# Three turned banks per attention couple, and the first layer of the short keys in full words

**Trace summary.** One profiled execution on the slowest core, in us unless ns is written; L12 is line 12 of the kernel. 1 busy time (PEld: TensorE's weight loads), 2 busy tenths in 40 slices (PEclk: granted clock), 3 DMA queues, 4 the chain that ended last, 5 costly groups with the idle time before them and its releaser, 6 DMA issues. The chain is left out here.

```text
span 2105.3 us, 30291 instructions
## 1 busy us (share of the span) xinstructions
PE 2071.7 (98%) x10254; PEld 1675.1 (80%) x10254; DVE 991.9 (47%) x1731; ACT 585.7 (28%) x1178; POOL 1297.0 (62%) x858
## 2 busy tenths in 40 slices
PE   8999999999999999999999999999999999999997
PEld 6888768788888887899888888888864488888886
DVE  4452464655551055556355554326366535555311
ACT  3211343422220054313242222000247632222100
POOL 6666637866667668433656666766755566666663
PEclk9999999999999999999999999999999999999998
DMA  5323373333233343211133333333410032333332
GB/s 178 98 90 98 89 107 112 100 100 99 91 110 109 101 142 101 61 61 41 61 93 97 100 95 95 110 100 95 165 51 2 3 99 90 100 92 97 100 110 70
DMA packets 55365, 195.25 MB, mean 93 GB/s; under 512 B 5971, under 2 KB 6163, under 8 KB 55028
## 3 DMA queue, kind: packets, MB, share of 16 engines
q1 hardware_dynamic: 50544, 181.95, 27.4%
q10 hardware_dynamic: 4740, 12.20, 2.9%
HBM read 188.10 MB, written 6.03 MB: 92 GB/s over the span
## 5 line engine op out<-in xcount | busy, mean ns | idle before, releaser
L716 POOL TENSOR_TENSOR wlo<-wraw,whi 128x1024 fp32r<-128x1024 f32 x338 | 817.6, 2419 | 28.2
L714 POOL TENSOR_SCALAR whi<-wraw 128x1024 fp32r<-128x1024 f32 x338 | 358.1, 1059 | 643.4 <-PE acc L833 606.8
L833 PE MATMUL acc<-xhi,whi 128*128 128x512 f32 x1776 | 697.9, 393 | 12.4 <-POOL wlo L727 9.5
L836 PE MATMUL acc<-xhi,wlo 128*128 128x512 f32 x1776 | 692.7, 390 | 0.0
L837 PE MATMUL acc<-xlo,whi 128*128 128x512 f32 x1776 | 692.5, 390 | 0.0
L833 PEld LDWEIGHTS acc<-xhi,whi 128*128 128x128 f32 x1776 | 334.3, 188 | 88.1 <-issue 13.1
L837 PEld LDWEIGHTS acc<-xlo,whi 128*128 128x128 f32 x1776 | 334.4, 188 | 70.5
L836 PEld LDWEIGHTS acc<-xhi,wlo 128*128 128x128 f32 x1776 | 334.5, 188 | 68.3 <-issue 0.2
L833 PE MATMUL acc<-fhi,whi 128*128 128x512 f32 x528 | 205.4, 389 | 0.0
L836 PE MATMUL acc<-fhi,wlo 128*128 128x512 f32 x528 | 205.4, 389 | 0.0
L837 PE MATMUL acc<-flo,whi 128*128 128x512 f32 x528 | 205.4, 389 | 0.0
(11 more groups left out here) (389 smaller groups left out, 2481.3 us busy)
## 6 DMA issues: line engine op xcount, KB each, us to landing
wraw<-in_weights SPq DMA_DIRECT2D x339, 512.0 KB, 3.5
distances<-vr ACTq DMA_DIRECT2D x1, 3840.0 KB
toep<-distances ACTq DMA_DIRECT2D x4, 768.0 KB, 7.7
h<-in_x_t SPq DMA_DIRECT2D x4, 512.0 KB, 7.8
mem<-in_mem_t ACTq DMA_DIRECT2D x2, 1024.0 KB, 14.4
out_t<-h SPq DMA_DIRECT2D x8, 256.0 KB, 2.2
dmf<-in_sums ACTq DMA_DIRECT2D x1, 576.0 KB, 5.0
p_f<-in_p_t ACTq DMA_DIRECT2D x1, 512.0 KB, 3.5
```

Of the source, the lines that this page charges most:

```text
L714: nc.gpsimd.tensor_scalar(whi[:, j, :], wraw[:, j % RAW, :], 1.0, 1.0, ALU.mult, ALU.mult).then_inc(sem["w_hi"], 1)
L716: nc.gpsimd.tensor_tensor(wlo[:, j, :], wraw[:, j % RAW, :], plain(whi[:, j, :]), ALU.subtract).then_inc(sem["w_split"], 1)
L833: m = nc.tensor.matmul(o, a_hi, b_hi, start=start, stop=False)
L836: nc.tensor.matmul(o, a_lo, b_hi, start=False, stop=False)
```

**Starting point.**

- median of 3 runs: 2106.66 us (2105.91 to 2108.47)
- profiled execution: 2107.14 us, span 2105.3 us
- TensorE busy: 2071.7 us, 98%
- GpSimd busy: 1297.0 us, 62%
- VectorE busy: 991.9 us, 47%
- ScalarE busy: 585.7 us, 28%

**Reference program.**

```python
def compress(t, j):                     # NC = 31 windows of 32 tokens, stride 16
    blocks = t[:, :, win] + cmp_pos[j]
    flat = blocks.reshape(B, G, NC, CMP_BLOCK * Dh)                 # 32 x 64 = 2048
    return jax.nn.silu(flat @ cmp_w1[j] + cmp_b1[j]) @ cmp_w2[j] + cmp_b2[j]
...
s_c = einsum(q, kc) + bias;  p_c = masked_softmax(s_c, d_c >= 0);  o_c = p_c @ vc
...                                     # selected (all blocks at this length) and window attention
o = gate0 * o_c + gate1 * o_s + gate2 * o_w
```

**Modification.** Three things are changed. In the causal couples, the blocks of the second and fourth block column are transposed into one bank, so a head has banks of 4, 4 and 2 blocks; the value products keep their parts, and VectorE's writing of a couple's output is tied to the last round instead of the last turn. The first layer of the short keys multiplies unsplit float32 weights and windows: its four weight units leave the ring, and are loaded by one transfer that ScalarE issues, and the windows are split no more. The compressed turns 0 and 1 come one projection later, the last compressed scores come after all projections, and VectorE works on them later.

```diff
+    w1 = put("w1", [P, 4, UNIT], 70 * KB)
+    zw = [put(f"zw{j}", [P, LP, NG * NCMP], (54 + 8 * j) * KB) for j in range(2)]
...
-        turns = [[dict(v=v(b), src=[offs[i] + b * P for i in range(b, TT)]) for b in range(TT)]
-                 for q, k, bias, v in heads]
+        turns = [[[dict(v=v(b), src=[offs[i] + b * P for i in range(b, TT)]) for b in together]
+                  for together in ((0,), (1, 3), (2,))] for q, k, bias, v in heads]
...
+        def hidden(j):
+            nonlocal t
+            open_tile(t)
+            for k in range(LP):
+                m = nc.tensor.matmul(bank(t, NG * NCMP), w1[:, 2 * j + k // 8, k % 8 * P:(k % 8 + 1) * P], zw[j][:, k, :],
+                                     start=k == 0, stop=k == LP - 1)
+            m.then_inc(sem["acc_ready"], 1)
+            t += 1
...
-                o, (c0, c1) = pvs[pairs_done % 2], place(c, k)
-                for e in range(2):
-                    m = nc.tensor.matmul(o[e * 64:e * 64 + 64, S - (c1 - c0):S], c["turns"][e][k]["v"], pts[:, e, c0:c1],
...
+                o, (c0, _) = pvs[pairs_done % 2], place(c, k)
+                for part in range(len(c["turns"][0][k])):
+                    size = P * len(c["turns"][0][k][part]["src"])
+                    for e in range(2):
+                        m = nc.tensor.matmul(o[e * 64:e * 64 + 64, S - size:S], c["turns"][e][k][part]["v"],
+                                             pts[:, e, c0:c0 + size], start=c["opens"] and k == 0,
...
+                    c0 += size
...
-        pe.wait_ge(sem["x_ready"], xs + 2)
-        xs += 2
         spread(xhi, xlo)
         xs += KD
+        pe.wait_ge(sem["zw_ready"], 2)
+        pe.wait_ge(sem["in_w1"], 16)
         for j in range(2):
-            stationary(zhi[j], zlo[j], LP, 1, n=NG * NCMP)
+            hidden(j)
...
         compressed_scores(1)
+        stationary(xhi, xlo, KD, 1)
         compressed_turn(0)
         stationary(xhi, xlo, KD, 1)
         compressed_scores(2)
         compressed_turn(1)
-        stationary(xhi, xlo, KD, 1)
...
             def output(g):
-                c, k = plan.turn(g)
-                if c is None or not c["closes"] or k != len(c["turns"][0]) - 1:
+                c, j = plan.round(g)
+                if c is None or not c["closes"] or j != len(c["items"][0]) - 1:
                     return
-                dve.wait_ge(sem["pv_done"], c["pv"] + k + 1)
+                dve.wait_ge(sem["pv_done"], c["pv"] + len(c["turns"][0]))
...
-        lows("nmix1", 0, KD - 2)
+        lows("nmix1", 0, KD // 2)
         stream_values(1)
         nw = NG * NCMP
-        lows("nmix1", KD - 2, KD)
+        lows("nmix1", KD // 2, KD)
...
-        for j in range(1, 3):
-            queries(WIDE + j, WIDE + j + 1)
-            compressed_scored(j)
-            compressed_inverted(j)
+        queries(WIDE + 1, WIDE + 2)
+        compressed_scored(1)
+        compressed_inverted(1)
+        queries(WIDE + 2, WIDE + 3)
         give(memory_query(0, take()))
         n.tell(sem["qkv_ready"])
-        softmaxes(plan_2, s_2, pt_2, {KD: last_query})
+        compressed_scored(2)
+        softmaxes(plan_2, s_2, pt_2, {2: lambda: compressed_inverted(2), KD: last_query})
...
         squares(tiles(h), sqbanks)
+        act.dma_start(w1[:, :, :], weights[N_UNITS:N_UNITS + 4].rearrange("u p n -> p u n")).then_inc(sem["in_w1"], 16)
         root(rstd, D, tokens=rstd_t[:, :])
...
         compressed_raised(0)
+        compressed_raised(1)
         for j in range(2):
             compressed_copied(j)
-            compressed_raised(j + 1)
+        compressed_raised(2)
```

More of the change, by code:

```diff
@@ L182, in weight_units @@
     spread(starts(heads, range(0, WIDE * P, P)))
-    for j in range(2):
-        tiles(a["cmp_w1_2"][j], [0])
     tiles(w[:, [nq + 3 * x + b for b in range(3) for x in NSA_ORDER]], [0], 3 * NH)
@@ L191, in weight_units @@
     ffn(a["w_up_2"][1], a["w_down_2"][1])
+    for j in range(2):
+        tiles(a["cmp_w1_2"][j], [0])
     return np.stack(u)
@@ L335 @@
            + 4 + 9 + 12 + 8 + U_FFN_UP + U_FFN_DOWN
-           + 8 + 4 + 4 + 4 + 9 + 8 + U_FFN_UP + U_FFN_DOWN)
+           + 8 + 4 + 4 + 9 + 8 + U_FFN_UP + U_FFN_DOWN)
 U_LATENT = 34 + 3 + 2 + 4
@@ L346 @@
 U_MEMORY = U_LATENT + 4 + 8 + 4 + U_FFN_UP + U_FFN_DOWN + 2 + 8 + 4 + 9 + 12
-U_BRANCH = U_MEMORY + 8 + U_FFN_UP + U_FFN_DOWN + 8 + 4 + 9 + 4
+U_BRANCH = U_MEMORY + 8 + U_FFN_UP + U_FFN_DOWN + 8 + 4 + 9
 class Count:
@@ L514, in build_program @@
     z = [put(f"z{j}", [P, NG, S], (12 + 8 * j) * KB) for j in range(2)]
-    zw = put("zw", [P, LP, NG * NCMP], 28 * KB)
-    zhi = [put(f"zhi{j}", [P, LP, NG * NCMP], at * KB, F32R) for j, at in enumerate((62, 78))]
-    zlo = [put(f"zlo{j}", [P, LP, NG * NCMP], at * KB, F32R) for j, at in enumerate((70, 54))]
+    w1 = put("w1", [P, 4, UNIT], 70 * KB)
+    zw = [put(f"zw{j}", [P, LP, NG * NCMP], (54 + 8 * j) * KB) for j in range(2)]
     hid = sq
@@ L542, in build_program @@
     names = ("w_open w_first w_split out_ready out_done w_used w_hi acc_free x_ready acc_ready ss_added rs_ready rt_ready rq_ready rs_taken "
-             "o_free bc_ready sc_ready pn_ready act_copied dve_copied t_ready pv_done r_ready sc_clear kc_ready qn_ready cs_scored cp_ready cr_ready cn_ready ct_ready pc_ready mq_ready zw_ready zh_ready mm_ready x_free prod_ready tap_ready y_ready yh_ready mix_ready mh_ready in_rel in_bk in_const "
+             "o_free bc_ready sc_ready pn_ready act_copied dve_copied t_ready pv_done r_ready sc_clear kc_ready qn_ready cs_scored cp_ready cr_ready cn_ready ct_ready pc_ready mq_ready zw_ready in_w1 mm_ready x_free prod_ready tap_ready y_ready yh_ready mix_ready mh_ready in_rel in_bk in_const "
              "qkv_ready lr_ready in_wg in_sums la_ready e_ready g_ready kout_ready st_ready og_ready "
@@ L585, in memory_couples @@
                                    bias=zeros, off=MEM * i) for i in range(TT)])
-                turns.append([dict(v=mv[layer][:, b, hd * MDH:(hd + 1) * MDH],
-                                   src=[MEM * i + b * P for i in range(TT)]) for b in range(MEM // P)])
+                turns.append([[dict(v=mv[layer][:, b, hd * MDH:(hd + 1) * MDH],
+                                    src=[MEM * i + b * P for i in range(TT)])] for b in range(MEM // P)])
             yield dict(items=items, turns=turns, dest=(xhi, xlo, 6 + pair), opens=True, closes=True, gate=None,
@@ L650, in place @@
     def place(c, k):
-        at = sum(len(x["src"]) for x in c["turns"][0][:k]) * P
-        return at, at + len(c["turns"][0][k]["src"]) * P
+        sizes = [P * sum(len(x["src"]) for x in parts) for parts in c["turns"][0]]
+        return sum(sizes[:k]), sum(sizes[:k + 1])
     def readers(c, k):
@@ L667, in turned_of @@
             return 0
-        return max([before["turn"] + 2 * k + e + 1 for k, y in enumerate(before["turns"][e])
+        return max([before["turn"] + 2 * k + e + 1 for k, parts in enumerate(before["turns"][e]) for y in parts
                     if any(a < x["off"] + x["n"] and x["off"] < a + P for a in y["src"])], default=0)
@@ L1122, in turn @@
                 for e in range(2):
-                    items, x = c["items"][e], c["turns"][e][k]
+                    items, blocks = c["items"][e], [a for x in c["turns"][e][k] for a in x["src"]]
                     pe.wait_ge(sem["pn_ready"], c["item"] + 2 * (len(items) - 1) + e + 1)
@@ L1132, in turn @@
                         pe.wait_ge(sem[who + "_copied"], count)
-                    for b, a in enumerate(x["src"]):
+                    for b, a in enumerate(blocks):
                         m = nc.tensor.transpose(sc[:, e, b * P:(b + 1) * P], s[:, 2 * c["slot"] + e, a:a + P], ident)
@@ L1147, in values @@
                     pe.wait_ge(sem["o_free"], pairs_done - 1)
-                o, (c0, c1) = pvs[pairs_done % 2], place(c, k)
-                for e in range(2):
-                    m = nc.tensor.matmul(o[e * 64:e * 64 + 64, S - (c1 - c0):S], c["turns"][e][k]["v"], pts[:, e, c0:c1],
-                                         start=c["opens"] and k == 0, stop=c["closes"] and last and c["compressed"] is None,
-                                         skip_group_check=True)
+                o, (c0, _) = pvs[pairs_done % 2], place(c, k)
[4 more added lines that the diff above has]
+                                             pts[:, e, c0:c0 + size], start=c["opens"] and k == 0,
+                                             stop=c["closes"] and last and c["compressed"] is None, skip_group_check=True)
+                    c0 += size
                 if last and c["compressed"] is not None:
@@ L1707, in copied @@
                     return
-                x = c["turns"][1][k]
                 dve.wait_ge(sem["t_ready"], c["turn"] + 2 * k + 2)
@@ L2146, in windows @@
             win = z[j][:, :, t0:t0 + CMP_S * NCMP].rearrange("p g (c l) -> p l g c", l=CMP_S)[:, 0:CMP_S:2]
```

(5 more changed lines are left out.)

**Estimate beforehand.** TensorE, busy 98% of the span, was taken to bound the kernel; 3.4 (first layer) + 4 (couples) + 1 (value wait) - 0.5 (compressed scores) = 8 us saved, giving 2098.6 us, range 2094.0 to 2103.0.

**Outcome.** Faster: a run takes 0.64% less time than it did.

The changed kernel takes 2093.93 us (median of 4 runs, 2092.47 to 2094.43) against 2107.05 us for the kernel before (4 runs): a ratio of 0.9936, with a 95% interval of 0.9919 to 0.9954. The profiled executions differ by more, 14.6 us of span; the rest of some 1.5 us lies in a stretch where nothing was changed (960 to 1020 us), in which the clock was granted at 0.97 in the profiled execution of the kernel before and at 1.00 in the one after.

The account below looks back on a forecast made before the run.

Parts of the forecast that it names:

- TensorE's shorter stream: Whole kernel: TensorE, busy 98% of the span, bounds it; only shortening its stream or ending its waits moves the end.
- First layer of the short keys: 64 full-word records of 7.1 to 7.4 us replace 96 split multiplications of 10.67 us: about 3.4 us saved.
- Causal couples: Merging the one-block bank's transposes and value products saves 0.29 us a couple, 4.6 us over 16; counted as 4.
- The feared wait of 0.7 us for every full bank: Attention, strongest adverse case: VectorE paces the opening, each full-bank turn waits 0.7 us for its copy; about 2113 us.
- The wait for the values: TensorE's 1.0 us wait for the last value tile should go, with fewer halves made ahead of it.
- the forecast's premise that the relief of the other engines is worth nothing by itself: Work taken from GpSimd, ScalarE and VectorE runs beside TensorE's stream and by itself gains nothing.
- Compressed scores: Last ones stand right ahead of the attention, VectorE's 2 to 4 us on them before its first round: 0.5 us lost.
- Outputs at the last round: Writing of a couple's output by VectorE, tied to the last round: the prediction gave it no term.
- the waits around the change were of a microsecond or less: TensorE around the change: the waits that end on it were taken to be a microsecond or less.

**Why the prediction was right and wrong.**

The side was right and the size was not: 8 us were forecast, to 2098.6 us, and 13.1 came, to 2093.93 us. The main cause of the gain is TensorE's shorter stream, as forecast: it gives 3.6 us in the first layer of the short keys, 3.5 us in the causal couples of the second attention and 0.8 us net in the first. The rest is waits of TensorE on VectorE and GpSimd. Two gains of this kind, 2.4 and 1.8 us, came from a new order of the instructions, as putting the old order back showed; the forecast had no term for the first and a loss of 0.5 us for the second, and so its sum fell short. A third, 1.1 us, was counted, and its cause was not separated.

- **First layer of the short keys, 3.4 us forecast: right.** It went from 10.67 to 7.06 us. A record costs 0.11 us in either form, and 64 full-word records replace 96 of the split kind. TensorE's weight load is busy for 10.67 of the 10.70 us before and for 7.00 of 7.00 after, so the loads of 128 columns set the pace of both, not the 124 columns that pass: full-word records in which only 64 columns pass start 0.113 us apart as well (16 compressed-score records from 1523.25 to 1525.06), and split products of 256 columns 0.12 us (1487.13 to 1487.25). The Trainium skill ("TensorE: Matmul & The Clock Gate", section "LDWEIGHTS (loading the stationary operand)") gives a load as columns / 1.2 in ns, 107 ns for 128 columns; the 0.110 us measured here agree.
- **Causal couples, 4 us forecast over 16: right, and for the reason given.** 3.5 and 0.8 us came. With four banks put back alone, a couple took 8.50 instead of 8.20 us and the second attention 3.5 us more, with no waits on VectorE or GpSimd in it: TensorE saves the two small groups. The first attention gained 1.3 us (39.98 instead of 41.28 from its first scores to the first product of the next layer), of which 0.5 were given back before the linear attention's first state product; 0.44 of them stand in one place, where TensorE came to a weight unit earlier than GpSimd had split it (two starts 0.67 us apart instead of 0.23). The feared wait of 0.7 us for every full bank did not come: the listed waits for copies by VectorE between 1500 and 1700 us are 0.2 us in all, and the first attention has one of 0.3 us for a copy by ScalarE.
- **The wait for the values, 1 us forecast: right in size, its cause open.** 1.1 us; VectorE starts to empty the tiles ahead of TensorE's last product, and with four low halves made before them instead of six. But VectorE and ScalarE had also been relieved of the window halves, and no run parts the two. An estimate from the trace of the changed kernel speaks for the relief: VectorE comes to the first low half 7.4 us ahead of TensorE's last product (1479.72 and 1487.13) where it was 6.5 us before (1482.63 and 1489.15), and the sixth high half is ready at 1485.91, so that six low halves of 0.69 us would have been done by about 1486.7, still ahead of that product. If so, the forecast's premise that the relief of the other engines is worth nothing by itself does not hold here.
- **Compressed scores, a loss of 0.5 us forecast: wrong in sign.** This is one of the two steps that failed. The forecast looked at VectorE's work ahead of the attention's first round, and left out that a projection of 5.4 us now stands ahead of compressed turn 0. With the old order put back alone, two waits of 0.48 us (on GpSimd's probabilities) and 0.84 us (on VectorE's queries) returned, and the way from the first compressed scores to the attention took 24.6 instead of 22.8 us: a gain of 1.8 us. The feared loss did not come: the second attention took 125.1 us in both orders. VectorE did start on the attention's first scores late, at 1547.96, 1.9 us behind TensorE's, but TensorE had four banks and parts of the query projection to go on with, and the first transposes come 11.5 us after the first scores (1546.09 to 1557.55), as before.
- **Outputs at the last round: no term at all in the sum.** This is the other step that failed. Writing a couple's output at its last round moves nothing for the causal couples, where the last round was already the place of the last turn, but the two memory couples (heads that attend to the memory) have two turns in four rounds, and their output moves by two rounds. With their outputs alone put back, the two output instructions of a couple (0.67 and 0.69 us) stood ahead of the scores of 512 keys and of a full-bank copy, TensorE waited 1.42 us for the copy and 0.55 us for another one behind the second couple's output, and the second attention took 127.5 instead of 125.1 us: 2.4 us. The forecast had held that the waits around the change were of a microsecond or less; the trace before has this one, of 1.4 us. The Trainium skill ("TensorE: Matmul & The Clock Gate", section "Architectural detail: the array is 16× 32×32, not 1× 128×128") calls VectorE's queue a strict first-in, first-out one; the trace agrees, as VectorE's copy comes only behind the outputs and scores that stand ahead of it, at 1585.72, where ScalarE copied the bank of the other head at 1583.60.
- **The range.** Its lower end, 2094.0 us, was set for the counted terms; it had no room for waits that a moved instruction can end.

The sum from the stages: 3.6 + 3.5 + 2.4 + 1.8 + 1.1 + 0.8 (first attention, net) = 13.2 us, against 13.1 measured. With the banks, the memory outputs and the compressed turns all put back, what was left of the change was worth 4.9 us, against 3.6 + 1.1 from the stages.

**What to carry to other kernels.**

On an engine that is busy nearly all the time, count instructions and groups, and read what sets their pace: where weight loads do, two full-word records are cheaper than three split ones. With 512 columns it is the other way in this kernel: two full-word records with the compressed values take 1.05 us (1656.51 to 1657.56), three split ones 0.68 (1490.00 to 1490.68). Then go through every line of the diff that moves an instruction in another engine's queue, and look in the trace of before for a wait that ends on the instructions behind it: a term for each, also for those that look like tidying. A wait of half a microsecond to one and a half is small in the list of waits, and yet the stages in which such waits ended gained 5.3 us, against 7.9 us for the work removed from TensorE.

**What had not been expected of the hardware.**

The price of a place in a queue: two instructions of VectorE, 1.36 us together, put two rounds earlier cost TensorE 1.42 us in one wait, and with the same two of a second couple 2.4 us in the stage, though VectorE is busy for only 47% of the span. The cost lies in the order and not in the work: VectorE's instructions on the outputs are the same in both kernels.
